# Weight sums of the seven-product projections: POOL in place of DVE

### What is the reference?

```python
def hybrid_mixer(h, ...):            # second block, once per layer
    ...                              # projections, two attentions (ya, yb)
    yc = ssd_chunked(xs, dt, a, bm, cm) + d_skip[:, None] * xs   # state space
    yc = rms_norm(yc.reshape(b, s, SSM_W) * silu(z_c), ssm_norm_w)
    y = concatenate([ya, yb, yc], axis=-1)                       # 256 x 2048
    return y @ w_out                                             # 2048 x 1024

def memory_cross_attention(h, mem_n, wq, wk, wv, wo):
    ...                              # attention on 256 memory tokens
    return out @ wo                                              # 1024 x 1024

for l in range(2):
    x = x + hybrid_mixer(rms_norm(x, norm_mix_w[l]), ...)
    x = x + memory_cross_attention(rms_norm(x, norm_xq_w[l]), ...)
return rms_norm(x, final_norm_w)
```

### Which lines change?

The weight sums of both blocks of the state-space stage's `Sevenths`, and of block 1 of the memory stage's, are issued on POOL, one after the other. In the state-space stage POOL begins when ACT has finished the reads of the twelfth head. DVE keeps the row sums and the additions of the products.

```diff
--- before.py
+++ after.py
@@ -414,7 +414,7 @@
                 pass
         return run
 
-    def run_stage(tensor=None, vector=None, scalar=None, sync=None):
+    def run_stage(tensor=None, vector=None, scalar=None, sync=None, gpsimd=None):
         if hosted():
             return run_guest(host[0], tensor, vector, scalar, sync)
         if host[0]:
@@ -428,6 +428,8 @@
                     run_vector(vector, dve)
             if scalar:
                 block.scalar(whole(scalar))
+            if gpsimd:
+                block.gpsimd(gpsimd)
 
             @block.sync
             def _(sp):
@@ -1297,8 +1299,9 @@
 
         ORDER = ("p1", "p2", "p5", "p6", "p3", "p7", "p4")
 
-        def __init__(self, keys, rows, row_sums, weight_sums, before=0, scales=None):
+        def __init__(self, keys, rows, row_sums, weight_sums, before=0, scales=None, on_pool=None):
             self.keys, self.sums, self.before, self.scales = keys, weight_sums, before, scales
+            self.on_pool = len(keys) if on_pool is None else on_pool
             self.a11, self.a12, self.a21, self.a22 = (rows[:, 4 * h:4 * h + 4, P * t:P * t + P] for t in range(2) for h in range(2))
             self.s1, self.s2, self.s3, self.s4 = row_sums
 
@@ -1363,22 +1366,34 @@
                 dve.wait_ge(*rows_mixed.at(i))
             dve.tensor_tensor(out=dst, in0=x, in1=y, op=op).then_inc(*rows_mixed.one())
 
-        def mix_weights(self, dve, b, i):
+        def mix_weights(self, eng, b, i):
 
             b11, b12, b21, b22 = self.quarters(b)
             t1, t2 = self.sums
-            dve.wait_ge(*landing[self.n0 + b])
+            eng.wait_ge(*landing[self.n0 + b])
             if i == 0 and b:
-                dve.wait_ge(*self.done(b - 1, "p5"))
+                eng.wait_ge(*self.done(b - 1, "p5"))
             if i == 1:
-                dve.wait_ge(*weights_mixed.at(4 * b + 1))
+                eng.wait_ge(*weights_mixed.at(4 * b + 1))
                 if b:
-                    dve.wait_ge(*self.done(b - 1, "p6"))
+                    eng.wait_ge(*self.done(b - 1, "p6"))
             if i == 3:
-                dve.wait_ge(*weights_mixed.at(4 * b + 2))
-                dve.wait_ge(*self.done(b, "p2"))
+                eng.wait_ge(*weights_mixed.at(4 * b + 2))
+                eng.wait_ge(*self.done(b, "p2"))
             dst, x, y = ((t1, b12, b11), (t2, b22, t1), (b12, b22, b12), (b21, b21, t2))[i]
-            dve.tensor_tensor(out=dst, in0=x, in1=y, op=ALU.subtract).then_inc(*weights_mixed.one())
+            eng.tensor_tensor(out=dst, in0=x, in1=y, op=ALU.subtract).then_inc(*weights_mixed.one())
+
+        def pool(self, eng):
+
+            for b in range(self.on_pool, len(self.keys)):
+                if b:
+                    eng.wait_ge(*weights_mixed.at(4 * b))
+                for i in range(4):
+                    self.mix_weights(eng, b, i)
+
+        def mix_here(self, dve, b, i):
+            if b < self.on_pool:
+                self.mix_weights(dve, b, i)
 
         def add(self, dve, b, name, *parts):
 
@@ -1426,25 +1441,25 @@
                     known(dve)
                 elif b == 0:
                     self.mix_rows(dve, 0)
-                    self.mix_weights(dve, 0, 0)
+                    self.mix_here(dve, 0, 0)
                     self.mix_rows(dve, 1)
-                    self.mix_weights(dve, 0, 1)
+                    self.mix_here(dve, 0, 1)
                     self.mix_rows(dve, 2)
-                    self.mix_weights(dve, 0, 2)
+                    self.mix_here(dve, 0, 2)
                     self.mix_rows(dve, 3)
                 else:
-                    self.mix_weights(dve, b, 2)
-                self.mix_weights(dve, b, 3)
+                    self.mix_here(dve, b, 2)
+                self.mix_here(dve, b, 3)
                 self.add_first(dve, b)
                 self.add(dve, b, "p2", (0, 0))
                 if b and b < last:
-                    self.mix_weights(dve, b + 1, 0)
+                    self.mix_here(dve, b + 1, 0)
                 self.add_fifth(dve, b)
                 self.add(dve, b, "p6", (0, 1), (1, slice(0, 2)))
                 if b == 0 and b < last:
-                    self.mix_weights(dve, b + 1, 0)
+                    self.mix_here(dve, b + 1, 0)
                 if b < last:
-                    self.mix_weights(dve, b + 1, 1)
+                    self.mix_here(dve, b + 1, 1)
                 self.add(dve, b, "p3", (0, 1))
                 self.add(dve, b, "p7", (1, slice(0, 2)))
                 self.add(dve, b, "p4", (1, 0))
@@ -3486,7 +3501,7 @@
         order = [(0, 0), (0, 1), (1, 0), (1, 1), (0, 2), (1, 2), (0, 3), (1, 3)]
         sums = [four(v) for v in (proj2[:, 0, 2304:2816], proj2[:, 1, 2304:2816], heads[:, 2304:2816], heads[:, 2816:3328])]
         last_out = Sevenths([("w_out2", l, b, 1) for b in range(2)], y_t[:, 8:16, :], sums, [four(proj2[:, t, 1280:2304]) for t in range(2)],
-                            22, [stats[:, 16 + t:17 + t] for t in range(2)])
+                            22, [stats[:, 16 + t:17 + t] for t in range(2)], 0)
 
         def summed(h):
 
@@ -3620,13 +3635,8 @@
                     with_skip(dve, 1)
                 elif h in (11, 12):
                     gate(dve, h - 5)
-                elif h == 13:
-                    last_out.mix_weights(dve, 0, 0)
                 elif h == 14:
-                    last_out.mix_weights(dve, 0, 1)
                     add_half(dve, 0)
-                elif h == 15:
-                    last_out.mix_weights(dve, 0, 2)
             rows_of(dve, 1)
             add_half(dve, 1)
             dve.wait_ge(*emptied.at(8))
@@ -3693,7 +3703,11 @@
                 act.activation(squares[:, t, 0:512], y_v[:, t, 1536:2048], ACT.Square,
                                accum_out=stats[:, 2 + t:3 + t]).then_inc(*ready_a.one())
 
-        run_stage(tensor, vector, scalar)
+        def gpsimd(pool):
+            pool.wait_ge(*read_a.at(12))
+            last_out.pool(pool)
+
+        run_stage(tensor, vector, scalar, gpsimd=gpsimd)
 
     def second_layer(l):
         home = second_home(l)
@@ -3745,8 +3759,8 @@
         attention_stage(units, turned[:, 0:1792], 256)
         open_stage()
         sums = [four(lifted[:, 2048 + 512 * i:2560 + 512 * i]) for i in range(4)]
-        out_ = Sevenths([("w_mo_2", l, b) for b in range(2)], o_t, sums, [four(heads[:, 1024 * i:1024 * i + 1024]) for i in range(2)])
-        run_stage(out_.tensor, out_.vector)
+        out_ = Sevenths([("w_mo_2", l, b) for b in range(2)], o_t, sums, [four(heads[:, 1024 * i:1024 * i + 1024]) for i in range(2)], on_pool=1)
+        run_stage(out_.tensor, out_.vector, gpsimd=out_.pool)
 
     def final_stage():
         open_stage()
```

### What did one profiled run look like?

How to read it: one execution, slowest core, us unless ns; L and a number is a source line. 1 busy time by engine, 2 the same in 40 slices (tenths; PEclk the granted TensorE clock), 3 DMA queues, 4 the chain that set the end, 5 groups by cost and what they waited for, 6 DMA issues and landing times. The chain is left out here.

```text
span 3559.2 us, 31602 instructions
## 1 busy us (share of the span) xinstructions
PE 2663.9 (75%) x9157; PEld 1394.0 (39%) x9157; DVE 2419.0 (68%) x5442; ACT 708.2 (20%) x1917; POOL 1479.1 (42%) x1582
## 2 busy tenths in 40 slices
PE   6998767785698666873187885298408899999998
PEld 2444633223363233221022482142202265685577
DVE  1232787988887777879955469877895546653565
ACT  1021100322123200320032220032003203410341
POOL 0000265675556665776773035567677400000000
PEclk8999879996899878996599987699759999999999
DMA  8656599999999999999998359999999853334322
GB/s 317 247 173 249 224 379 395 405 393 341 381 399 367 367 404 403 409 401 358 409 409 306 109 215 366 406 394 409 407 409 409 336 195 124 111 122 155 137 95 78
DMA packets 345655, 1086.60 MB, mean 305 GB/s; under 512 B 32656, under 2 KB 41356, under 8 KB 338188
## 3 DMA queue, kind: packets, MB, share of 16 engines
q0 software_dynamic: 227216, 849.45, 61.0%
q1 hardware_dynamic: 118268, 235.12, 18.7%
HBM read 1080.21 MB, written 4.24 MB: 305 GB/s over the span
## 5 line engine op out<-in xcount | busy, mean ns | idle before, releaser
L2794 ACT ACTIVATE heads<-common,dots 128x128 f32<-128x128 f32 x768 | 289.3, 398 | 622.7 <-PE psum L2810 490.7
L2810 PE MATMUL psum<-proj,heads 128*128 128x512 f32 x378 | 209.2, 646 | 206.4 <-ACT heads L2794 180.5
L2760 DVE SCALAR_TENSOR_TENSOR lent<-lent,psum 128x1024 f32<-128x1024 f32 x278 | 330.3, 1217 | 41.3 <-DMA lent<-in_peer_u_dram,picks_u 37.2
L1217 PE MATMUL psum<-ring,turned 128*128 128x512 f32 (+1 forms) x800 | 331.7, 575 | 26.9 <-DMA ring<-in_w_out_dram 8.3
L2850 POOL DMA_INDIRECT lent<-in_peer_u_dram,picks_u x278 | 262.0, 942 | 200.7 <-DVE lent L2760 118.1
L2810 PE MATMUL psum<-lent,heads 128*128 128x512 f32 x520 | 282.3, 635 | 42.1 <-DMA lent<-in_peer_v_dram,picks_u 29.3
L2850 POOL DMA_INDIRECT proj<-in_peer_u_dram,picks_u x196 | 183.9, 938 | 277.8 <-DVE picks_u L2545 164.4
L2850 POOL DMA_INDIRECT lent<-in_peer_v_dram,picks_u x260 | 249.9, 961 | 106.4 <-PE psum L2810 40.6
L2047 PE MATMUL psum<-ring,turned 128*128 128x512 f32 x512 | 237.0, 622 | 45.4 <-DVE mixed L2101 21.7
L2768 DVE SCALAR_TENSOR_TENSOR psum<-lent,dots,psum 128x512 f32<-128x512 f32 x260 | 196.0, 754 | 96.3 <-DMA lent<-in_peer_v_dram,picks_u 86.1
L2760 DVE SCALAR_TENSOR_TENSOR proj<-proj,psum 128x1024 f32<-128x1024 f32 x196 | 234.8, 1218 | 32.2 <-DMA proj<-in_peer_u_dram,picks_u 26.0
(11 more groups left out here) (457 smaller groups left out, 4860.2 us busy)
## 6 DMA issues: line engine op xcount, KB each, us to landing
ring<-in_w_in_dram SPq DMA_DIRECT2D x37, 2048.0 KB, 9.5
lent<-in_w_in_dram SPq DMA_DIRECT2D x9, 2048.0 KB, 8.0
ring<-in_w_out_dram SPq DMA_DIRECT2D x9, 2048.0 KB, 8.0
ring<-in_peer_wq_dram SPq DMA_DIRECT2D x9, 2048.0 KB, 14.3
proj<-in_ada_w_dram POOLq DMA_DIRECT2D x14, 1024.0 KB, 6.6
heads<-in_ada_w_dram POOLq DMA_DIRECT2D x13, 1024.0 KB, 7.0
gate_rows<-in_ada_w_dram POOLq DMA_DIRECT2D x13, 1024.0 KB, 7.0
lent<-in_w_out_dram SPq DMA_DIRECT2D x5, 2048.0 KB, 7.9
```

Source lines behind the costliest of these rows:

```text
L1217: mm = pe.matmul(psum[:, b % nb, 0:cols], lhs(k, it), w[:, kk, :], start=k == 0, stop=k == k_total - 1)
L2760: dve.scalar_tensor_tensor(out=src, in0=src, scalar=1.0, in1=kept_row, op0=ALU.mult, op1=ALU.mult, accum_out=weight).then_inc(rows_used.se ...
L2794: act.activation(diags[n % DIAGS], ident, ACT.Copy, scale=dots[:, j:j + 1]).then_inc(diag_ready.sem, 1)
L2810: pe.matmul(kept_row[:, 0:512], diags[n % DIAGS], row_slot(r)[:, 0:512], start=j == 0, stop=j == PICKS - 1).then_inc(pe_rows.sem, 1)
```

### How long did it take before?

| | us |
|---|---|
| median of 3 runs (lowest to highest) | 3558.95 (3556.92 to 3560.41) |
| profiled execution, its own time | 3560.97 |
| its span in the profile | 3559.2 |
| PE busy, share of the span | 2663.9 (75%) |
| DVE busy | 2419.0 (68%) |
| ACT busy | 708.2 (20%) |
| POOL busy (issue of gathers, first 3/4 of the span) | 1479.1 (42%) |

### What was predicted before the run?

The prediction took PE to bound the projection ending each stage, with DVE's lateness after PE counting. Two layers' state-space gain of 2.44 us, nothing from memory stages: 3558.95 - 2.44 = 3556.5 us, range 3553 to 3561.

### Did it help?

Run time stayed within half a per cent, up by 0.26%.

The changed kernel takes 3567.36 us (median of 12 runs, 3560.99 to 3572.92) against 3556.31 us (12 runs) for the kernel before: ratio 1.0026, 95% interval 1.0017 to 1.0034, which is 9.2 us (6.0 to 12.1) more. The ratio is not the quotient of the two medians, which lie 11.05 us apart; the two means lie 9.3 us apart. The forecast was 3556.5 us, unchanged within 0.2%.

What follows compares the result with a forecast made beforehand.

Steps and rivals of the forecast that it cites:

- PE bounds the projection, and DVE's lateness behind PE's end is what counts: Seven-product projection ending both kinds of stage: PE's gapless matmuls bound it; DVE's last state-space addition ended 1.69 us after PE.
- A sum on POOL costs about twice DVE's 1.22 us, and up to 3.8 us each PE would not wait: State-space stage's five POOL sums: an estimated 2.4 us each, below the 3.8 us each available before the last product.
- Relieved of the sums, DVE keeps up with PE, and a state-space stage ends 1.22 us earlier: End of state-space stage: without sums DVE ends 0.47 us after PE, at 3108.44; two layers give 2.44 us.
- In the memory stages nothing comes of it: End of memory stage: DVE already waits 0.51 us for PE before the last addition, so moving sums brings nothing.
- The rival, that the two engines hinder each other in memory: POOL sums take 4.5 us; last product 3.5 us late per state-space stage, 2.4 per memory stage; 3570.8 us; chance 0.07.

### Why was the prediction wrong?

The change let POOL make the sums of weight quarters that a seven-product projection needs, to free DVE; 3556.5 us was forecast (no visible change), and the kernel became slower by 0.26% (0.17% to 0.34%), 9.2 us. **The main cause: POOL's sums hold up DVE's short instructions at the end of each state-space stage.** The root that scales every addition takes some 2.6 us alone; with POOL's sums beside it, from the row sum ahead of it to its end, 11.65 us pass instead of 3.16. DVE then ends its additions 4.72 us after PE instead of 1.69: 3.03 us per layer, some 6 of the 9.2 us. This was shown from both sides: with POOL waiting until the root was done, and nothing else of the change altered, the kernel took 0.9995 (0.9985 to 1.0004) of the time before the change; with the kernel before the change and four idle sums on POOL beside the root, it took 1.0042 (1.0027 to 1.0058); there DVE's own fourth weight sum came late behind the held root, and PE waited 6.30 us for it.

Point by point:

- *PE bounds the projection, and DVE's lateness behind PE's end is what counts.* Right. PE's products kept their spacing, and from the first product on the stage lengthened by DVE's lateness alone.
- *A sum on POOL costs about twice DVE's 1.22 us, and up to 3.8 us each PE would not wait.* Right: 2.35 to 2.37 us undisturbed, and PE waited for none. The Trainium skill, "GPSIMD Engine Reference", section "3.1 Elementwise — side-by-side cycle accounting", states 1.96 times; the trace agrees, with 1.93.
- *Relieved of the sums, DVE keeps up with PE, and a state-space stage ends 1.22 us earlier.* This is the step that failed. It took DVE's remaining work at its old lengths, without looking at which of it runs while POOL works. A row sum and three of the root's instructions were held, each until a sum of POOL ended: 11.65 - 3.16 = 8.5 us, more than the 5.5 us that the rest of DVE's work there became shorter without its five sums (13.38 us instead of 18.84). Without the overlap the step holds: with POOL waiting for the root, the stretch from the first product to the next stage's first matmul became 1.16 us shorter in layer 0 and 0.80 us in layer 1, where 1.22 had been forecast.
- *In the memory stages nothing comes of it.* Right: 25.32 us in both kernels, and with only this part of the change the time was 1.0004 (0.9995 to 1.0013). There DVE's work beside POOL is additions that read PSUM.
- *The rival, that the two engines hinder each other in memory,* was named (slower by over 0.2% had a chance of 0.07), but with the wrong victim: POOL's sums were to become slow, 4.5 us, and PE to wait for them. POOL's sums took 2.35 to 3.2 us; it was DVE that waited.

Two smaller terms were missed. In the head loop the first three sums hold DVE's head products (2.16 and 2.59 us instead of 0.56), 0.6 us per layer; with these sums put behind the head loop the 0.6 us were gone. And after the longer pause PE starts the next stage at half clock in both layers. The view of windows, the first 4 us of that stage in the changed kernel, both layers (busy time and count of each engine, then the granted clock, 0.50 being 1.2 of 2.4 GHz):

```profile
3112.24:3116.20 3.96, 3.96 (x17) 3.75 (x18) 2.84 (x11) 2.44 (x6) 0.00 (x0) 0.50 1.10 422
...
3479.89:3483.90 4.01, 4.01 (x18) 3.77 (x19) 2.89 (x12) 2.49 (x6) 0.00 (x0) 0.50 1.05 415
```

The same in the kernel before, where PE had paused 2.08 us:

```profile
3110.05:3114.00 3.95, 2.91 (x21) 2.60 (x22) 3.27 (x13) 3.19 (x8) 0.00 (x0) 1.00 1.04 399
...
3472.62:3476.60 3.98, 3.96 (x19) 3.41 (x20) 3.27 (x14) 3.15 (x8) 0.00 (x0) 0.59 1.04 394
```

That next stage, from its first matmul to the following stage's, takes 33.07 and 33.35 us instead of 32.34 and 32.72. Together: 2 x 3.03 + 2 x 0.6 + 0.73 + 0.63 = 8.6 us of the 9.2 measured (6.0 to 12.1); the remaining 0.6 us lies within the interval. The term of the clock was read from traces and not tested by itself: with POOL waiting for the root and for the head loop, PE paused 0.92 and 1.28 us, was granted its full clock, and that next stage took 32.34 and 32.13 us.

### What carries over to other kernels?

Before work is moved from DVE to POOL, list what DVE will run at the same time: instructions that read only SBUF may each cost a whole POOL instruction, however short they are, so a chain of tiny dependent ones was a bad neighbour here, and additions from PSUM a harmless one. Place POOL's long instructions beside PSUM work, if need be by making POOL wait; here one wait took the whole loss back. An engine's idle time in the profile before is no reserve if the new neighbour stretches what is left on it.

### What did the runs show of the hardware?

- DVE instructions with two operands in SBUF (TENSOR_TENSOR on two columns, 2.30 us instead of 0.15, and SCALAR_TENSOR_TENSOR of the gate, 2.85 us instead of 0.68) and TENSOR_SCALAR with one (2.25 instead of 0.17) did not end before POOL's two-operand sum had ended. The two-column ones ended 0.02 to 0.03 us behind it, a row sum of 0.69 us alone 0.55 us behind it. Ten additions with an operand in PSUM took 6.64 us beside POOL and 6.63 without. The Trainium skill, "SBUF — State Buffer", section "Who interferes with whom", states that a DVE instruction with two SBUF inputs contends with a GpSimd one that reads SBUF, that `tensor_scalar` contends when it runs in a 2-port mode, that the first to issue holds the shared ports for its whole instruction while the other waits, and that a DVE instruction with at most one SBUF input outside the 2-port modes is free. The trace agrees for two inputs, with 2.30 us for two columns, ending 0.02 us after POOL's sum, and for the additions from PSUM; in which mode the held TENSOR_SCALAR ran, no run here shows.
- The hold goes both ways: in the changed kernel POOL's sums took 2.5 to 3.2 us where a DVE instruction on 384 columns or more that reads only SBUF was running as they began (3.16 us for the one that began 0.95 us before such an instruction ended), and 2.35 to 2.37 us elsewhere, also while a two-column one waited for them.
- PE was granted 0.50 of its clock for the first 4 us after pauses of 5.11 and 5.13 us (the two layers of the changed kernel), and 1.00 after one of 0.92 us (POOL waiting for the root and the head loop, layer 0); after 2.08 us it was once 1.00 and once 0.59.
